# Order of VectorE's work in the down groups of an encoder layer: residual additions, weight low parts and a hidden chunk's low part

**Profiler page.** The page is one execution under the profiler, slowest core; times in us unless marked ns, Lnnn a source line. Parts: engine busy times, 40 slices in busy tenths (PEclk is TensorE's granted clock), DMA queues, the critical chain, the costliest instruction groups (busy, mean ns, idle before and its releaser), DMA issues.

```text
span 2799.2 us, 31878 instructions
## 1 busy us (share of the span) xinstructions
PE 2635.1 (94%) x13699; PEld 2232.0 (80%) x13699; DVE 1331.7 (48%) x1217; ACT 554.6 (20%) x599; POOL 23.1 (1%) x48
## 2 busy tenths in 40 slices
PE   7999999999999999898989779999999999999996
PEld 6888888888888878787878667788888888888884
DVE  4323343233432468877778775533333233333334
ACT  5111111111111132222322333311111111111114
POOL 0000000000000000000000000000000000000000
PEclk9999999999999999999999789999999999999998
DMA  4111111111111121010110201101111111111101
GB/s 130 38 38 39 38 38 35 35 39 38 38 39 31 57 80 46 21 45 26 31 33 33 97 29 57 43 31 38 38 39 38 39 38 38 39 38 31 38 23 75
DMA packets 146064, 119.92 MB, mean 43 GB/s; under 512 B 3841, under 2 KB 127937, under 8 KB 145921
## 3 DMA queue, kind: packets, MB, share of 16 engines
q1 hardware_dynamic: 141312, 98.64, 11.5%
q0 software_dynamic: 4608, 19.04, 1.7%
HBM read 103.18 MB, written 14.48 MB: 42 GB/s over the span
## 4 chain that ended last, share of the span: by engine, by line
PE 81%; DVE 10%; issue 4%; ACT 3%; DVEq 0%; DMA 0%; ACTq 0%; SPq 0%
PE PS L425 75%; DVE H L1214 2%; PE PS L599 2%; DVE T L1207 1%; DVE T L1205 1%; ACT WH L823 1%; DVE COUT L1440 1%; PE PS L604 1%; DVE BF L1329 0%; DVE BB L1329 0%; PE PS L631 0%; DVE AB L1327 0%; DVE WL L1111 0%; PE PS L729 0%; ACT Q L959 0%
## 5 line engine op out<-in xcount | busy, mean ns | idle before, releaser
L425 PE MATMUL PS<-XH,WH 128*128 128x512 f32 (+2 forms) x2976 | 763.0, 365 | 30.3 <-DVE XL L1172 12.1
L425 PE MATMUL PS<-XL,WH 128*128 128x512 f32 (+2 forms) x2976 | 750.2, 360 | 0.0
L425 PE MATMUL PS<-XH,WL 128*128 128x512 f32 (+2 forms) x2976 | 748.0, 360 | 0.0
L425 PEld LDWEIGHTS PS<-XH,WH 128*128 128x128 f32 x2976 | 499.0, 190 | 122.5 <-issue 27.4
L425 PEld LDWEIGHTS PS<-XL,WH 128*128 128x128 f32 x2976 | 500.4, 190 | 88.9
L425 PEld LDWEIGHTS PS<-XH,WL 128*128 128x128 f32 x2976 | 497.8, 190 | 88.1
L1214 DVE SCALAR_TENSOR_TENSOR H<-PS,H 128x1296 f32<-128x1296 f32 (+1 forms) x176 | 263.6, 1498 | 209.3 <-PE PS L425 209.3
L425 PE MATMUL PS<-HH,WH 128*128 128x512 f32 (+2 forms) x1056 | 269.1, 363 | 29.9 <-DVE H L1214 25.2
L1111 DVE TENSOR_TENSOR WL<-WR,WH 128x1024 fp32r<-128x1024 f32 (+1 forms) x171 | 205.6, 1203 | 185.4 <-ACT WH L823 185.3
L823 ACT ACTIVATE WH<-WR 128x1024 fp32r<-128x1024 f32 (+1 forms) x171 | 176.4, 1032 | 488.7 <-PE PS L425 474.7
L425 PE MATMUL PS<-HH,WL 128*128 128x512 f32 (+2 forms) x1056 | 264.6, 359 | 0.0
(11 more groups left out here) (210 smaller groups left out, 1272.4 us busy)
## 6 DMA issues: line engine op xcount, KB each, us to landing
WR<-in_ffn_w_gate SPq DMA_DIRECT2D x44, 512.0 KB, 3.7
WR<-in_ffn_w_up SPq DMA_DIRECT2D x44, 512.0 KB, 3.8
WR<-in_ffn_w_down SPq DMA_DIRECT2D x44, 512.0 KB, 3.5
WR<-in_w_in SPq DMA_DIRECT2D x28, 512.0 KB, 3.9
hsave<-H POOLq DMA_DIRECT2D x8, 648.0 KB, 3.2
XT<-in_x_sample SPq DMA_DIRECT2D x8, 512.0 KB, 10.6
out_sample<-XO SPq DMA_DIRECT2D x8, 512.0 KB, 5.4
H<-hsave POOLq DMA_DIRECT2D x5, 640.0 KB, 4.2
```

What stands on the lines that cost most here:

```text
L425: mm = nc.tensor.matmul(SET[s][:, o:o + b - a], wt[:, wat[0], wat[1]:wat[1] + P], x(a, b), start=first and wt is WH and x is xh, stop=last ...
```

**Old kernel.**

- time of the three runs: 2795.8, 2799.11, 2802.5 us; median 2799.11 us
- span of the profiled execution: 2799.2 us (no separate time of this execution is listed)
- PE busy: 2635.1 us, 94%
- DVE busy: 1331.7 us, 48%
- ACT busy: 554.6 us, 20%
- chain that ended last: PE 81%, DVE 10%, issue 4%, ACT 3%
- granted TensorE clock, 100 to 980 us and 1850 to 2700 us: 1.00 of full speed

**Task.**

```python
def rmsnorm(x, g):
    y = x * lax.rsqrt(jnp.mean(x * x, axis=-1, keepdims=True) + RMS_EPS)
    return y * g

def swiglu(x, w_gate, w_up, w_down):
    return (jax.nn.silu(x @ w_gate) * (x @ w_up)) @ w_down

h = h + FFN_RES * swiglu(rmsnorm(h, ffn1_norm[layer]), ffn1_w_gate[layer], ffn1_w_up[layer], ffn1_w_down[layer])
h = h + token_mixing(rmsnorm(h, mix_norm[layer]), ...)
h = h + FFN_RES * swiglu(rmsnorm(h, ffn2_norm[layer]), ffn2_w_gate[layer], ffn2_w_up[layer], ffn2_w_down[layer])
```

**Modification.** VectorE's order within a down of the loop. Before, each half began with the low part of the next weight unit (`split`), then came its four residual additions, with the low part of the hidden chunk (`hidden_lo`) behind the first addition of the first half. After, each half begins with its first residual addition, and `split` follows it; in the first half `hidden_lo` comes behind the second residual addition. The operations, their number, sizes and semaphores stay, as do the programs of the other engines, and so does the last down behind the loop.

```diff
                         for half in range(2):
-                            split(nxt())
                             for q in range(4):
                                 residual(4 * half + q)
-                                if half == 0 and q == 0:
+                                if q == 0:
+                                    split(nxt())
+                                if half == 0 and q == 1:
 
                                     hidden_lo(1 - g, t * 4 + (hid0 + 2 * g + 2))
```

**Predicted.** The prediction took TensorE at full clock to bound the feed-forward loops, with one stall per down. Removing 20 x 1.28 = 25.6 us from 2799.1 gave 2773.5 us, range 2768 to 2781.

**Outcome.** New time over old: 0.9906, so faster.

The median went from 2799.24 us (four runs, 2795.8 to 2802.5) to 2772.98 us (four runs, 2771.78 to 2774.72); the ratio is 0.9906, with a 95% interval of 0.9892 to 0.992. The profiled execution took 2773.0 us, with a span of 2771.1 us.

A forecast was written before the change was run, and what follows sets the result against it.

The forecast's parts named there:

- a stall of 1.28 us: Each down in the loops: three tiles should take 10.62 us but took 11.90; over 20 downs 25.6 us to gain.
- The lower bound: Stall at every down, counted only as the wait listed at the matmul itself: 20 x 1.03 = 20.6 us gain.
- 0.5 us to spare: VectorE in a down's first half: hidden low part ends at 565.9 us, third addition due at 566.4, no new wait.
- The way to slower: Second half's later low part delays the ring's next load; fully exposed 70 us less the gain, 2843 us; slower: chance 0.02.

The follow-up runs named there:

- first move alone: Kernel before with only the first half's weight low part moved behind the first residual addition, hidden low part still before the second: 2772.51 us, ratio 0.9899.

**Why the prediction was right, and which of its terms were a little off.**

**The main cause.** The output tiles of a down alternate between two PSUM sets, so tile 2 can't start before VectorE's residual addition has read tile 0. In each of the 20 downs in the loops, TensorE had waited for that set, because VectorE's next instruction in order, the low part of the next weights, was itself held 2.3 us for the high part that ScalarE makes. The change reads tile 0 first, and the wait is gone: from the read-out of the up unit (the matmuls just ahead of a down) to the third residual addition a down took 11.89 us before and 10.60 after in the first block, 11.78 and 10.40 in the second, 26.7 us in all, against a measured 26.3 (2799.24 to 2772.98 us). That the set was read late because VectorE held to its program order agrees with the Trainium skill, "TensorE: Matmul & The Clock Gate", section "Architectural detail: the array is 16× 32×32, not 1× 128×128", which says that VectorE's queue is strictly first in, first out: in the trace of the kernel before, tile 0 of one down is due at 559.3 us (one tile's 3.54 us after the up unit) and its addition starts at 562.29, behind a low part that began at 561.14.

**The cause was tested from three sides.** With the first half's low part alone behind the first addition the kernel took 2772.51 us, the time of the full change; with the two other moves alone (the hidden chunk's low part behind the second addition, the second half's weight low part behind that half's first addition) 2798.71 us, a ratio to the kernel before of 0.9994 (0.9985 to 1.0004). With VectorE's order as before, and ScalarE's high part of these weights made earlier, it took 2773.14 us. So two of the three moves contribute nothing measurable, and the stall hung on the wait for ScalarE, which can be taken out at either engine.

**The size.** The prediction multiplied a stall of 1.28 us, read from one down of the first block as the excess over three tiles, by 20 downs: 25.6 us. The runs show 1.29 us there and 1.38 us in the second block, whose stall was not read separately, so the term came out 1.1 us too small. The forecast 2773.5 us, in a range of 2768 to 2781, is 0.5 us from the median; that it is so near is in part luck, as the runs of the kernel before alone spread from 2795.8 to 2802.5 us. The lower bound it named, the wait listed at the matmul itself, 1.03 us x 20 = 20.6 us, leaves out part of what a stall costs. TensorE's timeline in the kernel before, around one of the stalls:

```profile
562.07 0.75 PE L425 MATMUL PS<-HH,WL 128*128 128x512 f32 x3
563.84 0.86 PE L425 MATMUL PS<-HH,WH 128*128 128x512 f32 x3 [1.02 <-DVE H L1214]
564.54 0.74 PE L425 MATMUL PS<-HL,WH 128*128 128x512 f32 x3
565.12 0.76 PE L425 MATMUL PS<-HH,WL 128*128 128x512 f32 x3
565.71 0.75 PE L425 MATMUL PS<-HH,WH 128*128 128x512 f32 x3
```

Each line is one pass of three matmuls. Undisturbed passes start 0.59 us apart (565.12 to 565.71). The one behind the stall starts 1.77 us after the one ahead of it, and the next 0.70 us later, which is 1.18 and 0.11 us too much: 1.29 us lost, where the bracket shows 1.02.

**The new schedule.** The prediction had the first addition at 559.4 us, the second at 562.9, and 0.5 us to spare before the third; counted from the up unit's read-out at 555.79 us that is 3.6 and 7.1 us, and the trace after has 3.53 and 7.06 us, with VectorE idle for 0.61 us before the third.

**The way to slower** that it named, a later load of weights because the second half's low part comes later, did not happen: the two moves that contain it left the time where it was, and TensorE's waits for a weight low part are 4.0 us in two places both before and after.

**What the experiments' expectation missed.** When the hidden chunk's low part, too, was put ahead of the first addition, 28 us over the kernel before were expected and 47.6 measured. The failed step was to price the stall at full clock. The stall grew as expected, from 1.03 to 2.44 us (means of seven downs), but behind it the granted clock was 0.50 (1.2 GHz) in 15 of 20 downs, at a cost of 1.5 us each. The Trainium skill, "TensorE: Matmul & The Clock Gate", section "A second HAM failure mode: psum-queue depth-cycling", tells of frequent short idle times between groups of matmuls that cycle through PSUM and let the clock swing. The trace agrees in part: the clock falls at a wait for a PSUM set, but at a single one of 2.44 us in a down, with downs 87 to 90 us apart. Neither the kernel before, with its shorter stalls, nor the one after had such falls in the 20 downs of the loops (1.00 granted throughout), so no part of the 26.7 us came from the clock.

**What to carry to other kernels.**

Where two PSUM sets alternate, the read that frees a set belongs ahead of anything on the same engine that may wait for a third engine, as long as what it overtakes can wait, as the low parts could here; ask of each instruction in front of it not how long it runs but what it waits for. Look for such stalls at the seams between stages, in the wait list and by the distance from tile to tile: here TensorE was 94% busy, and each of these downs still lost 1.3 us. A stall that grows can cost more than its own length, as the longer one did here with the clock on top.

**What the runs showed of the hardware that was not expected.**

With the hidden chunk's low part ahead of the first addition, too, TensorE stood idle for 2.43 to 2.55 us in each of the 20 downs of the loops, and its granted clock fell to 0.50 at 15 of them; in the kernel before, idle for 1.02 to 1.15 us in the same places, it fell at none. In the last downs behind the loops TensorE is idle for 2.33 to 2.37 us in the kernels before and after alike, and there the clock fell at three of four. What spares the others is not shown. Where the clock had fallen by the end of the stall, the three matmuls of the first pass took up to 1.45 us instead of 0.86, and a down with a fall cost 1.5 us more. The profiled executions of the full change and of its first move alone also had 2 us more ahead of the first down than the others (its up unit ended at 125.16 and 124.76 us against 122.6 to 122.9), with a granted clock of 0.93 in the first 123 us of the full change against 0.96 before; why it fell there was not tried.
